# Gates of a two-way recurrence as pairs of 64-row products, with projection units evicted block by block

## The diff under test

1. The two heads of a channel tile go to two row halves of the array: for a direction, head r has one 64 x 128 matrix on rows 64r to 64r+63, whose columns hold both gates of that head. Products of head 0 go to banks 0 to 2, those of head 1 to banks 5 to 7, issued in turn. The columns are set so that ScalarE evicts each result in halves of 64 partitions, and for each direction it now makes four sigmoids of 64 partitions instead of two of 128.
2. Units of that stage run block by block in banks 4, 5, 3, and VectorE evicts the first two blocks together and the third by itself.
3. Gates of the forward direction run before the values unit, those of the backward direction behind it (in the first round the forward ones stand behind the first block of that unit). ScalarE and VectorE work through one direction and then the other, with sigmoid's tables loaded again between them.
4. The split of the gate weights, half as large, stands earlier in GpSimd's order in the first round.

```diff
+SPREAD, GATE_OUTS = 11, 4 * 2 * LT - 1
+FIRST_SPREAD = ((1, 4), (0, 3), (2, 5))
+LATER_SPREAD = ((0, 4), (1, 5), (2, 3))
+GATE_BLOCKS = (1, 2, 0)
...
-                split(l, 1, 0, done(l, j_gate(0)), wslots[1])
                 split_gates(l, 0)
+                split(l, 1, 0, done(l, j_x(0)), wslots[1])
                 split(l, 1, 1, done(l, j_gate(0)), wslots[0])
...
+            def spread_unit(l, unit, layout=LATER_SPREAD, behind_first=None):
+                i, skipped = stage_unit(l, unit), columns_skipped(l, unit)
+                pe.wait_ge(w_ready, l * COUNTED_UNITS + unit + 3)
+                for step, (b, bank) in enumerate(layout):
+                    if unit == u_v(0):
+                        if step == 0:
+                            pe.wait_ge(ps_free[1], FIRST + l * SET_JOBS[1] + 1)
+                        elif step == 2:
+                            pe.wait_ge(gates_out, gates_before(l, 0, 0) + 2)
+                    elif step == 0:
+                        pe.wait_ge(two_free, i)
+                    elif step == 1:
+                        t, kind = divmod(unit, 3)
+                        pe.wait_ge(gates_out, gates_before(l, t, 0 if kind == 2 else -1) + 2)
+                    else:
+                        pe.wait_ge(third_free, i)
+                    lead = skipped if b == 0 else 0
+                    for k in range(KT):
+                        w, x = wslot(1 - unit % 2, k), xtile(k)
+                        for n, (wp, xp) in enumerate(((w[0], x[0]), (w[0], x[1]), (w[1], x[0]))):
+                            ins = nc.tensor.matmul(banks[:, bank, lead:FULL.width(b)], wp, xp[:, b * BN + lead:b * BN + FULL.width(b)],
+                                                   start=k == 0 and n == 0, stop=k == KT - 1 and n == 2)
+                    if step == 1:
+                        ins.then_inc(two_blocks, 1)
+                    elif step == 2:
+                        ins.then_inc(mm_done, 1)
+                    if step == 0 and behind_first:
+                        behind_first()
+            def lru_gates(l, t, d):
+                if d == 0:
+                    pe.wait_ge(gates_ready, l * LT + t + 1)
+                    pe.wait_ge(xc_split, l * LT + t + 1)
+                    pe.wait_ge(ps_free[0], FIRST + l * SET_JOBS[0] + 2 + t)
+                    if t == 0:
+                        pe.wait_ge(sum_read, sum_index(l, PRE_MIX, NB - 1) + 3)
+                if t + d > 0:
+                    pe.wait_ge(gates_out, gates_before(l, t, d))
+                for b in GATE_BLOCKS:
+                    if b == GATE_BLOCKS[-1] and t + d > 0:
+                        if t == 0:
+                            pe.wait_ge(third_free, stage_unit(l, u_v(0)) + 1)
+                        else:
+                            pe.wait_ge(two_free, stage_unit(l, u_v(t) if d else u_gate(t)) + 1)
+                    for n, (wp, xp) in enumerate(((0, 0), (0, 1), (1, 0))):
+                        for r in range(2):
+                            rows = slice(64 * r, 64 * r + 64)
+                            ins = nc.tensor.matmul(head_banks(r)[:, b, 0:FULL.width(b)], gates_hl[rows, wp, d, :], xc_hl[rows, xp, FULL.used(b)],
+                                                   start=n == 0, stop=n == 2)
+                ins.then_inc(mm_done, 2)
...
-                unit_with(l, u_v(0), j_v(0), {})
-                lru_gates(l, 0)
+                spread_unit(l, u_v(0), FIRST_SPREAD, lambda: lru_gates(l, 0, 0))
+                lru_gates(l, 0, 1)
                 for t in range(1, LT):
-                    unit_with(l, u_x(t), j_x(t), {})
+                    spread_unit(l, u_x(t))
                     decays(l, t - 1)
-                    unit_with(l, u_gate(t), j_gate(t), {})
-                    unit_with(l, u_v(t), j_v(t), {})
-                    lru_gates(l, t)
-                unit_with(l, U_Q, J_Q[0], {})
-                decays(l, 3)
+                    spread_unit(l, u_gate(t))
+                    lru_gates(l, t, 0)
+                    spread_unit(l, u_v(t))
+                    lru_gates(l, t, 1)
+                spread_unit(l, U_Q)
+                decays(l, LT - 1)
...
-                    for n, (out, bias) in enumerate(((lr[:, 0], P_BAF), (li[:, 0], P_BXF), (lr[:, 1], P_BAB), (li[:, 1], P_BXB))):
-                        j = j_lru(t, n)
-                        if n == 0:
+                    def gate_outputs(d):
+                        if d == 0:
                             act.wait_ge(ylru_done, FIRST + l * LT + t)
-                        act.wait_ge(mm_done, FIRST + done(l, j))
-                        nc.scalar.activation(blk(out), ps(j), ACT.Sigmoid, bias=par[:, l, bias + t:bias + t + 1])\
-                            .then_inc(ps_free[j % 2], 1)
-                    for d in range(2):
-                        act.wait_ge(ps_free[j_lru(t, 2 * d) % 2], FIRST + freed(l, j_lru(t, 2 * d)))
+                        act.wait_ge(mm_done, FIRST + done(l, j_gates(t, d)))
+                        a, x = (lr[:, d], P_BAF + 8 * d), (li[:, d], P_BXF + 8 * d)
+                        for r in (1, 0):
+                            kept = slice(64 * r, 64 * r + 64)
+                            for part in (r, 1 - r):
+                                out, bias = (a, x)[part != r]
+                                ins = nc.scalar.activation(blk(out)[kept], head_banks(r)[64 * part:64 * part + 64], ACT.Sigmoid,
+                                                           bias=par[kept, l, bias + t:bias + t + 1])
...
+                    def root(d):
                         act.wait_ge(lru_v, (l * LT + t) * 2 + d + 1)
                         nc.scalar.activation(lt_[:, d, 0:NT], lt_[:, d, 0:NT], ACT.Sqrt).then_inc(lru_root, 1)
+                    gate_outputs(0)
+                    decay_rate(0)
+                    root(0)
+                    nc.scalar.preload_act_table_set("sigmoid_and_others")
+                    gate_outputs(1)
+                    decay_rate(1)
+                    if t == 0:
+                        act.wait_ge(ps_free[1], FIRST + l * SET_JOBS[1] + 1)
+                    else:
+                        act.wait_ge(third_free, stage_unit(l, u_gate(t)) + 1)
+                    nc.scalar.activation(gg[:, t, 0:NT], gg[:, t, 0:NT], ACT.Gelu_apprx_tanh).then_inc(gelu_done, 1)
+                    root(1)
...
-                branch_in(0)
-                gate_in(0)
-                conv(0)
+                x_tile, q_scale = xb[:, 2:2 + NP], DK ** -0.5
+                first_branch_in()
+                tap(0, 0)
+                tap(0, 1)
+                scaled_out(l, j_gate(0), 0, done(l, j_gate(0)), blk(gg[:, 0, :]))
+                tap(0, 2)
+                tap(0, 3)
+                scaled_out(l, J_ZG, 0, done(l, J_ZG), blk(acc[:, :]))
                 branch_split(0)
-                scaled_out(l, J_ZG, 0, done(l, J_ZG), blk(acc[:, :]))
-                values_in(0)
+                gated_input(0, 0)
+                two_out(u_v(0), vT[:, 0, :])
+                input_decay(0, 0)
+                third_out(u_v(0), j_v(0), vT[:, 0, :])
                 for t in range(1, LT):
-                    gated_input(t - 1)
-                    input_decay(t - 1)
-                    branch_in(t)
+                    root_in(t - 1, 0)
+                    scan(t - 1, 0)
+                    gated_input(t - 1, 1)
+                    two_out(u_x(t), x_tile)
+                    input_decay(t - 1, 1)
+                    third_out(u_x(t), j_x(t), x_tile)
                     conv(t)
+                    root_in(t - 1, 1)
                     decay_in(t - 1)
                     branch_split(t)
-                    root_in(t - 1)
-                    scans(t - 1)
-                    gate_in(t)
+                    scan(t - 1, 1)
+                    two_out(u_gate(t), gg[:, t, :])
                     lru_result(t - 1)
-                    values_in(t)
+                    third_out(u_gate(t), j_gate(t), gg[:, t, :])
                     decay_sums(t - 1)
-                gated_input(LT - 1)
-                input_decay(LT - 1)
-                scaled_out(l, J_Q[0], 0, done(l, J_Q[0]), blk(q_plain[0][:, :]), factor=DK ** -0.5)
-                decay_in(3)
-                root_in(LT - 1)
-                scans(LT - 1)
+                    gated_input(t, 0)
+                    two_out(u_v(t), vT[:, t, :])
+                    input_decay(t, 0)
+                    third_out(u_v(t), j_v(t), vT[:, t, :])
+                root_in(LT - 1, 0)
+                scan(LT - 1, 0)
+                gated_input(LT - 1, 1)
+                two_out(U_Q, q_plain[0], q_scale)
+                input_decay(LT - 1, 1)
+                third_out(U_Q, J_Q[0], q_plain[0], q_scale)
+                decay_in(LT - 1)
+                root_in(LT - 1, 1)
+                scan(LT - 1, 1)
                 lru_result(LT - 1)
...
-                w_gates[l, head // 2, r:r + 64, n, r:r + 64] = a[name][l, head]
```

(146 more changed lines are left out.)

35 lines of the change are left out of this document (8 added, 27 removed).

## The program it belongs to

```python
y_lru, per layer, on the 512 columns x_br and the 512 columns gate_br of z = rmsnorm(h) @ w_in:

def rglru_direction(xc, wa, ba, wx, bx, lam, reverse):
    B, T, _ = xc.shape
    xh = xc.reshape(B, T, LRU_HEADS, LRU_HEAD_DIM)          # 8 heads of 64
    r = jax.nn.sigmoid(jnp.einsum('bthi,hij->bthj', xh, wa).reshape(B, T, LRU_WIDTH) + ba)
    i = jax.nn.sigmoid(jnp.einsum('bthi,hij->bthj', xh, wx).reshape(B, T, LRU_WIDTH) + bx)
    log_a = -LRU_C * r * jax.nn.softplus(-lam)
    a = jnp.exp(log_a)
    u = jnp.sqrt(-jnp.expm1(2.0 * log_a)) * (i * xc)
    _, h = lax.associative_scan(_lin_combine, (a, u), axis=1, reverse=reverse)
    return h

def rglru_group(...):
    xc = centred_dwconv(x_br, conv_w, conv_b).astype(jnp.float32)      # width 4
    h = (rglru_direction(xc, ..., reverse=False) + rglru_direction(xc, ..., reverse=True))
    return h.astype(x_br.dtype) * jax.nn.gelu(gate_br)

def hybrid_mixer(h, w_in, ...):
    z = h @ w_in
    x_br, gate_br, q, k, v, g_out, zg_f, zg_b = jnp.split(z, IN_SPLITS, axis=-1)
    y_lru = rglru_group(x_br, gate_br, ...)
    y_gla = gla_group(q, k, v, g_out, zg_f, zg_b, ...)
    return jnp.concatenate([y_lru, y_gla], axis=-1) @ w_out
```

## Where the time went without the edit

| | |
|---|---|
| time, median of 3 (lowest to highest) | 2212.72 us (2212.7 to 2214.07) |
| span of the profiled execution | 2209.4 us |
| TensorE busy (PE) | 2186.9 us, 99% |
| VectorE busy (DVE) | 1640.6 us, 74% |
| ScalarE busy (ACT) | 899.8 us, 41% |
| GpSimd busy (POOL) | 342.9 us, 16% |
| chain that ended last | PE 87%, DVE 8%, ACT 2%, issue 2% |

### One profiled run, no edit

How to read it: one execution, slowest core, us unless ns; L and a number is a source line. 1 busy time by engine, 2 the same in 40 slices (tenths; PEclk the granted TensorE clock), 3 DMA queues, 4 the chain that set the end, 5 groups by cost and what they waited for, 6 DMA issues and landing times.

```text
span 2209.4 us, 34577 instructions
## 1 busy us (share of the span) xinstructions
PE 2186.9 (99%) x13888; PEld 1990.1 (90%) x13888; DVE 1640.6 (74%) x1649; ACT 899.8 (41%) x1053; POOL 342.9 (16%) x195
## 2 busy tenths in 40 slices
PE   8999999999999999999999999999999999999998
PEld 7999989999999999999989999887788888888888
DVE  7788635576878877979687886354768779779897
ACT  4564424352433433333354653242524433433435
POOL 3333215112000000000313322151130000000000
PEclk9999999999999999999999999999999999999999
DMA  4111102255653654554341111022556544643744
GB/s 145 41 54 32 37 20 96 73 180 191 252 183 138 221 187 160 194 202 172 110 142 42 53 39 39 20 96 69 179 208 231 190 182 168 237 171 127 253 152 153
DMA packets 126928, 300.49 MB, mean 136 GB/s; under 512 B 9840, under 2 KB 29552, under 8 KB 126832
## 3 DMA queue, kind: packets, MB, share of 16 engines
q1 hardware_dynamic: 59568, 172.58, 21.9%
q10 hardware_dynamic: 67264, 126.55, 16.7%
HBM read 265.24 MB, written 33.85 MB: 135 GB/s over the span
## 4 chain that ended last, share of the span: by engine, by line
PE 87%; DVE 8%; ACT 2%; issue 2%; DMA 0%; POOL 0%; SPq 0%; DVEq 0%; ACTq 0%; POOLq 0%
PE banks L808 26%; PE banks L1142 23%; PE banks L1179 22%; PE banks L978 5%; PE banks L865 3%; DVE lr L2205 1%; PE banks L870 1%; PE banks L1279 1%; PE banks L853 1%; PE banks L852 1%; PE banks L1286 1%; PE banks L1256 1%; PE banks L1235 1%; PE banks L1294 1%; DVE xc L2234 1%
## 5 line engine op out<-in xcount | busy, mean ns | idle before, releaser
L808 PE MATMUL banks<-X,w_hl 128*128 128x348 f32 (+3 forms) x3264 | 556.9, 329 | 0.0
L808 PEld LDWEIGHTS banks<-X,w_hl 128*128 128x128 f32 x3264 | 522.8, 188 | 17.1 <-issue 3.0
L1142 PE MATMUL banks<-X,w_hl 128*128 128x260 f32 (+1 forms) x2268 | 363.4, 320 | 0.0
L1142 PEld LDWEIGHTS banks<-X,w_hl 128*128 128x128 f32 x2268 | 323.9, 188 | 34.1 <-DVE Y L2468 0.4
L1179 PE MATMUL banks<-sum_hi,w_hl 128*128 128x260 f32 (+1 forms) x1440 | 310.5, 320 | 0.0
L708 POOL TENSOR_SCALAR w_hl<-w_raw 128x1024 fp32r<-128x1024 f32 x59 | 69.5, 1178 | 1155.8 <-PE banks L1142 515.7
L1179 PEld LDWEIGHTS banks<-sum_hi,w_hl 128*128 128x128 f32 x1440 | 223.6, 188 | 21.1
L1179 PE MATMUL banks<-sum_lo,w_hl 128*128 128x260 f32 (+1 forms) x720 | 191.1, 320 | 0.0
L712 POOL TENSOR_TENSOR w_hl<-w_raw,w_hl 128x1024 fp32r<-128x1024 f32 x59 | 174.6, 2959 | 4.9
L1795 ACT ACTIVATE sum_hi<-hid 128x1040 fp32r<-128x1040 f32 (+1 forms) x72 | 76.8, 1066 | 200.1 <-PE banks L1179 200.1
L2537 DVE TENSOR_TENSOR Y<-banks,Y 128x520 f32<-128x520 f32 (+1 forms) x144 | 122.5, 872 | 21.6 <-PE banks L1179 20.8
(11 more groups left out here) (271 smaller groups left out, 3706.9 us busy)
## 6 DMA issues: line engine op xcount, KB each, us to landing
w_raw<-w_units SPq DMA_DIRECT2D x142, 512.0 KB, 3.5
r<-w_units SPq DMA_DIRECT2D x88, 512.0 KB, 4.0
X<-t_mem ACTq DMA_DIRECT2D x52, 520.0 KB, 5.5
X<-t_mem ACTq DMA_DIRECT2D x52, 512.0 KB, 5.4
X<-t_mem SPq DMA_DIRECT2D x32, 520.0 KB, 5.6
X<-t_mem SPq DMA_DIRECT2D x32, 512.0 KB, 5.8
t_extra<-t_mem ACTq DMA_DIRECT2D x19, 520.0 KB, 4.4
t_extra<-t_mem ACTq DMA_DIRECT2D x19, 512.0 KB, 5.3
```

What stands on the lines that cost most here:

```text
L808: ins = nc.tensor.matmul(out[:, b, lead:t.width(b)], wp, xp[:, b * t.bn + lead:b * t.bn + t.width(b)], start=first and n == 0, stop=last a ...
L1142: ins = nc.tensor.matmul(banks[:, first + b, 0:t.block], wp, xp[:, b * t.block:(b + 1) * t.block], start=opens and (half, kk, i) == (0, 0, ...
```

## On the chip

The edit cost 1.2% of the run time.

The kernel after takes 2239.08 us (median of 4, 2238.41 to 2239.49), the kernel before 2212.71 us beside it: ratio 1.0119, 95% interval 1.0107 to 1.0131. It is 26.4 us slower. The spans of the two profiled executions, 2237.8 and 2209.4 us, differ by 28.4 us.

What follows compares the result with a forecast made beforehand. TensorE paced rounds before (42.1 us); after, VectorE's work and waits would set 42.9, with TensorE waiting. Per layer -12.2 + 11.6 + 3.4 + 3 = +6, twice 12 us: 2223 us, 2202 to 2236 in 8 cases of 10.

Steps and rivals of the forecast that it cites:

- its sum: Recurrence stage, per layer: -12.2 + 11.6 + 3.4 + 3 = +6 us, twice that 12 us slower.
- pairs of 64-row products cost half: Gate products, recurrence stage: 61 ns against 141 in attention, so TensorE needs 3.05 us less a round, 12.2 a layer.
- VectorE's work and its longer waits: Recurrence rounds: VectorE's 38.7 us busy plus 6.2 of waits and split evictions gives 44.9, less 2: 42.9 us.
- 2 us of its held-up work taken off: Recurrence rounds: convolution's first tap, 2.83 us beside GpSimd's weight split, should move clear of it, saving VectorE 2 us.
- nearly 4 us in each of three rounds: Recurrence stage: TensorE, needing about 39 us, waits this long within rounds of 42.9; 11.6 us a layer.
- the waits at the two ends of the stage: Recurrence stage, per layer: 3.4 us before the first gates, about 3 more in the first and last rounds.
- The way to the faster side: VectorE's GpSimd-lengthened operations shrink 4 us or more, waits overlap, rounds take 39 us: near 2201 us; faster by over 0.2%: 0.27.

Runs made afterwards that it cites:

- both cuts: The kernel after with two 128-partition sigmoids per direction and without GpSimd's low-part subtractions for twelve weight units a layer: 2195.55 us, 0.9927 of before.

## Afterwards

### Why the prediction had the side right and the size wrong

The forecast was 2223 us, slower by some 10 (its sum gives 12), with a range up to 2236; measured were 2239.1, slower by 26.4. The main cause: in the recurrence stage TensorE no longer sets the pace. A chain that runs through VectorE, ScalarE and back to TensorE does, and it takes 44.6 us a round (one round is one channel tile: three projection units and four gate matrices), where TensorE alone needs 39.6 and the kernel before needed 42.1. Three things lengthen that chain. VectorE's operations lose 6 to 7 us a round beside GpSimd's, as they did before, when it cost nothing: with GpSimd's subtractions for the weights of the stage left out the kernel after took 2204.0 us, and the kernel before 2211.2, the same as with them. Sigmoids on 64 partitions cost as much as those on 128 (1.13 us), so TensorE waits 1.1 us longer for a bank that they empty. And behind the longer wait TensorE's clock falls for a while, which is 1.55 us a round. With two whole sigmoids in place of four halves the last two were gone from the rounds, and the kernel took 2215.6 us. With both cuts it took 2195.6 us.

Point by point:

- That pairs of 64-row products cost half: nearly right. The 36 gate products of a round took 2 x 1.68 us in place of 6.11, 2.75 less where 3.05 were forecast, and rounds free of waits 39.6 us where 39 were. The Trainium skill, in "TensorEngine Tiling (Array Packing)", section "PSUM Bottleneck", says that tiling speeds up TensorE but not the evacuation of PSUM. The trace agrees: pairing alone, with the order of before, took 2285.2 us, as TensorE waited 4.79 and 2.45 us a round for half sigmoids.
- That VectorE's work and its longer waits would make a round of 42.9 us, 2 us of its held-up work taken off: right in size, in part by luck. In a round with TensorE's clock granted in full, 43.05 us, VectorE was busy for 37.4 us, where 37.2 were forecast, and waited for 5.3, where 5.7 were. But the 2 us were to come from the convolution's first tap alone, clear of GpSimd's split of weights. That tap did shrink, from 2.83 to 1.02 us; the taps behind it took 6.01 us in place of 3.99, and the product with the gate 3.32 in place of 1.24, as GpSimd's splits caught these. What gave it back were the scans, which were forecast to stay as they were: the two of the recurrence took 4.71 us in such a round in place of 7.54. The Trainium skill, in "SBUF — State Buffer", section "Who interferes with whom", says that a VectorE instruction with two SBUF inputs contends with a GpSimd instruction that reads SBUF, that one with at most one SBUF input, outside the modes that use both ports, does not, and that the order of issue decides who blocks. The trace agrees: the product, begun 1.0 us into GpSimd's subtraction, ended 1.1 us after it, while an eviction from PSUM, which has one such input, kept its 0.85 us beside GpSimd.
- That TensorE's waits would cost their own length and no more ("nearly 4 us in each of three rounds"): this is the step that failed. The sum has no term for TensorE's clock. In each of the six rounds, counted from x unit to x unit, the clock fell once behind a wait, to a mean of 0.96 over the round, and the matmuls there took 1.55 us longer. As TensorE is itself part of the chain, the round grew with them: counted from the end of one wait for the half sigmoids to the end of the next, two rounds in a row took 43.05 us without such a stretch and 44.6 with one, in both layers. That is some 9 of the 16 us missed.
- That the waits at the two ends of the stage would cost 3.4 and 3 us a layer: mis-sized, and this is most of the rest. TensorE waited 8.0 us in the start of each layer: 1.46 and 2.47 us (in the second layer 1.41 and 2.47) before the first gates, about as forecast, but then 4.10 us for an eviction queued behind an operation of VectorE that GpSimd held up. In the first layer the first gate products also met the slow clock, 2.92 us where the second layer's took 1.70. So the start took 7.3 us longer in the first layer and 6.3 in the second, though it holds a pairing that saves 2.75. The end took 30.43 us, as before.
- The way to the faster side (VectorE's held-up operations shrink and rounds go at TensorE's pace) did not come about by itself. With GpSimd's subtractions left out it was what happened: 39.7 us a round and 2204.0 us, near the 2201 that were named for it.

That the slow stretches set 1.55 of the 44.6 us is read from neighbouring rounds of one execution, and fits the run with whole sigmoids. No run keeps the waits and takes away the slow stretches alone, so the 9 us for the six rounds are an estimate from these rows; the kernel would still be slower than before without them.

### What to carry to other kernels

When a change makes the pacing engine faster, add up the next chain with the waits that are now hidden in its slack: they come out at full length. Where TensorE is part of that chain, a wait can cost more than its length: here its clock fell behind waits of 2 to 4 us, for 1.55 us more a round. The time that an operation loses beside another engine moves to its neighbour when the order shifts: here it left the first tap and the scans and came back in the other taps and the product; it went for the most part when GpSimd's work was left out. Packing two products into the row halves of the array nearly halves TensorE's time (6.11 to 3.4 us here), but count the evictions: where the results must be read in halves of the partitions, the reading engine's time doubles (1.13 us for 64 partitions as for 128).

### What the runs showed of the hardware

TensorE's clock fell to its lower level (1.2 of 2.4 GHz) behind some of its waits. Windows of TensorE in the kernel after (us, busy, granted clock, DMA share, GB/s):

```profile
69.90:74.00 4.10, 4.10 (x18) 0.58 0.02 4
74.00:79.00 5.00, 5.00 (x33) 1.00 0.43 131
148.00:152.00 4.00, 3.87 (x15) 0.58 0.00 0
152.00:157.60 5.60, 5.60 (x37) 1.00 0.00 0
```

A mean of 0.58 holds both levels. The first stretch follows a wait of 4.10 us, the second waits of 0.86 and 2.07; the units there took 1.55 us longer (13.22 for 11.67, 9.43 for 7.87). It did not always fall: behind waits of 0.86 and 2.06 us a round earlier the same 48 matmuls took 7.87 us, and the first gate products, behind the same 2.47 us of waiting, took 2.92 us in the first layer and 1.70 in the second. So a wait of TensorE can cost some 1.5 us on top of itself; why the clock fell behind one wait and not behind another of the same length stays open. With two whole sigmoids in place of four halves, where the single waits in a round were 0.86 to 1.02 us, no stretch of matmuls in the rounds was lengthened.
